# Norm borders reordered in a two-block transformer kernel: sums inside products, tiles ahead of additions, the last down tile by token halves

### What does this kernel compute?

```python
def rmsnorm(x, gain):
    xf = x.astype(jnp.float32)
    y = xf * lax.rsqrt(jnp.mean(xf * xf, axis=-1, keepdims=True) + EPS)
    return y.astype(x.dtype) * gain

# first block
xn = rmsnorm(h, norm_mix_g); proj = xn @ w_in          # forgetting attention and spatial gating follow
h = h + mix @ w_out                                    # border 1 is between this line
h = h + conv_ffn(rmsnorm(h, norm_ffn_g), w_up, conv_w, conv_b, w_down)   # and this one
x = rmsnorm(h, norm_final_g)                           # border 2: two norms in a row, then w_in of block 2
# second block
h = modulate(rmsnorm_2(x, g_attn_norm), sh_a, sc_a); proj = h @ w_in     # two attentions follow
x = x + g_a * (mixed @ w_out)                          # border 3 is between this line
h = modulate(rmsnorm_2(x, g_mlp_norm), sh_m, sc_m)     # and this one
x = x + g_m * ((silu(gate) * val) @ w_down)            # gate, val = causal_dwconv(h @ w_up)
```

### What does the change do?

At borders 1 and 3 the second half's root moves from tile 6 to tile 7, ScalarE's square of the third piece from in front of all tiles to tile 2, VectorE's addition of that square from tile 2 to tile 3, and the quarters of the next weight chunk from tiles 5, 7, 9, 11 to tiles 5, 8, 10, 12. At border 2 the four quarters of the last down tile run in the order (0,0), (0,1), (1,0), (1,1); the chunk that (0,1) needs is split in two parts (6 and 5 blocks of 128 columns); the next two weight chunks are split by quarters between the norm tiles, the first at tiles 1 to 4 and the second at tiles 9 to 12; the residual addition and the square of the second half move from tile 3 to tile 7; the second root moves from tile 7 to tile 8; two tile banks are used up to tile 12 before the third joins; and TensorE takes the second half's sums after five tiles in place of three.

```diff
--- before.py
+++ after.py
@@ -32,6 +32,7 @@
 
 CHUNK = 2048
 DOWN_CHUNK = KF // 2 * P
+DOWN_PART = 6 * P
 PAIR_COLS = CHUNK // KD
 N_ADA = 6 * D // P
 ADA_EARLY = 6
@@ -229,7 +230,7 @@
 
             s = Stage()
             s.tiles, s.third = tile_banks, third
-            s.second_root = KD - 2 if third == 6 else KD - 1
+            s.second_root = min(third + 1, KD)
             s.sq, s.acc, s.ss, s.rstd, s.tmp, s.hi, s.lo = sems(name, "sq", "acc", "ss", "rstd", "tmp", "hi", "lo")
             return s
 
@@ -247,7 +248,7 @@
             return s
 
         norm_mix, norm_ffn, norm_final, norm_attn2, norm_mlp2 = [
-            norm_stage(*x) for x in (("nmix", (6, 7, 0)), ("nffn",), ("nfin",), ("natt", (4, 5, 7), 4), ("nmlp",))]
+            norm_stage(*x) for x in (("nmix", (6, 7, 0)), ("nffn",), ("nfin",), ("natt", (4, 5, 7), KD + 4), ("nmlp",))]
         mod_done = sem("mod_done")
         res_out1, res_down1, res_out2, res_down2 = [residual_stage(x) for x in ("ro1", "rd1", "ro2", "rd2")]
         up1, up2 = up_stage("up1", "conv_w", "conv_b"), up_stage("up2", "conv_w2", "conv_b2")
@@ -467,7 +468,7 @@
                         ins = pool.tensor_tensor(wl[slot][:, part], raw[slot][:, part], wh[slot][:, part].bitcast(F32), ALU.subtract)
                     ins.then_inc(lo_done, 1)
 
-            def low_edge(n, quarter0):
+            def low_edge(n, quarter0, by_quarter=False):
 
                 slot, w = n % 2, chunk_width(n) // 4
                 for x in range(4):
@@ -477,6 +478,8 @@
                         pool.wait_ge(hi_done, n + 1)
                     part = slice(w * x, w * x + w)
                     ins = pool.tensor_tensor(wl[slot][:, part], raw[slot][:, part], wh[slot][:, part].bitcast(F32), ALU.subtract)
+                    if by_quarter and x < 3:
+                        ins.then_inc(lo_first, 1)
                 ins.then_inc(lo_done, 1)
 
             pool.memset(ones[:, :], 1.0).then_inc(setup1, 1)
@@ -526,8 +529,17 @@
             lows(BASE1["out"] + 2, BASE1["up"] + 1)
             low_edge(BASE1["up"] + 1, 0)
             lows(BASE1["up"] + 2, N1)
-            lows(N1, base, DOWN_CHUNK)
-            lows(base, base + 2)
+            lows(N1, base - 1, DOWN_CHUNK)
+            slot = (base - 1) % 2
+            for x, part in enumerate((slice(0, DOWN_PART), slice(DOWN_PART, DOWN_CHUNK))):
+                if x == 0:
+                    pool.wait_ge(hi_edge, 4)
+                else:
+                    pool.wait_ge(hi_done, base)
+                pool.tensor_tensor(wl[slot][:, part], raw[slot][:, part], wh[slot][:, part].bitcast(F32), ALU.subtract).then_inc(
+                    (lo_first, lo_done)[x], 1)
+            low_edge(base, 4, True)
+            low_edge(base + 1, 7)
             pool.wait_ge(res_down1.h, KD + 1)
             made = 0
 
@@ -556,7 +568,7 @@
             lows(base + 2, BASE2["mkv"])
             low_quarters(BASE2["mkv"], BASE2["out"] + 2)
             lows(BASE2["out"] + 2, BASE2["up"] + 1)
-            low_edge(BASE2["up"] + 1, 3)
+            low_edge(BASE2["up"] + 1, 10)
             lows(BASE2["up"] + 2, BASE2["down"])
             lows(BASE2["down"], N_CHUNKS, DOWN_CHUNK)
 
@@ -597,9 +609,9 @@
                 elif edge:
                     ins.then_inc(hi_edge, 1)
 
-            def quarters(n, used, value):
-
-                return {KD + x: lambda x=x: split_quarter(n, x, used, value) for x in range(4)}
+            def quarters(n, used, value, tiles):
+
+                return {tile: lambda x=x: split_quarter(n, x, used, value, True) for x, tile in enumerate(tiles)}
 
             def square(norm, m, ready, value, added, tokens=slice(0, T), room=SQUARES):
 
@@ -676,12 +688,10 @@
                 piece(res, norm, 0)
                 piece(res, norm, 1)
                 norm_rsqrt(norm, 0, eps_c)
-                piece(res, norm, 2)
 
             def after_out(res, norm, base):
 
-                return {4: lambda: piece(res, norm, 3)} | {
-                    5 + 2 * x: lambda x=x: split_quarter(base + KD // 2 - 1, x, res.mm, WHOLE + len(PIECES), True) for x in range(4)}
+                return {2: lambda: piece(res, norm, 2), 4: lambda: piece(res, norm, 3)} | quarters(base + KD // 2 - 1, res.mm, WHOLE + len(PIECES), (5, 8, 10, 12))
 
             def residual_down(res, norm, base, asides=()):
 
@@ -697,10 +707,17 @@
                     aside()
                     tile(2 + m, base + 2 * (2 + m))
                 m0 = 2 + len(asides)
-                with act.Fori(0, KD - 1 - m0) as i:
+                with act.Fori(0, KD - 1 - m0 - (norm is not None)) as i:
                     tile(i + m0, base + 2 * m0, i)
                 if norm is not None:
-                    split_next(base + 2 * KD - 2, res.mm, 2 * KD - 1)
+                    m = KD - 2
+                    split_next(base + 2 * m, res.mm, 2 * m + 1)
+                    n = base + 2 * m + 3
+                    act.wait_ge(res.mm, 2 * m + 2)
+                    act.wait_ge(landed[n % 2], 16 * (n // 2 + 1))
+                    act.activation(wh[n % 2][:, 0:DOWN_PART], raw[n % 2][:, 0:DOWN_PART], ACT.Copy).then_inc(hi_edge, 1)
+                    act.activation(wh[n % 2][:, DOWN_PART:DOWN_CHUNK], raw[n % 2][:, DOWN_PART:DOWN_CHUNK], ACT.Copy).then_inc(hi_done, 1)
+                    square(norm, m, res.h, m + 1, m + 1)
                     square(norm, KD - 1, res.h, KD, KD, half(0), DOWN_PIECES[0])
 
             def up(L, base):
@@ -875,7 +892,8 @@
             def last_half():
                 square(norm_final, KD - 1, res_down1.h, KD + 1, KD, half(1), DOWN_PIECES[1])
 
-            norm_high(norm_attn2, eps2_c, 0, {3: last_half} | quarters(N1 + N_DOWN - 1, res_down1.mm, 2 * KD + 1))
+            norm_high(norm_attn2, eps2_c, 0, {7: last_half} | quarters(N1 + N_DOWN - 2, res_down1.mm, 2 * KD, (1, 2, 3, 4))
+                      | quarters(N1 + N_DOWN - 1, res_down1.mm, 2 * KD + 1, (9, 10, 11, 12)))
             act.wait_ge(res_down1.h, KD + 1)
             load_rel(0, 0, 2)
             load_rel(1, 2, HEADS)
@@ -1080,7 +1098,7 @@
 
             def after_out(res, norm, gain):
 
-                return {0: lambda: piece_residual(res, gain, 2), 2: lambda: piece_square(norm, 2),
+                return {2: lambda: piece_residual(res, gain, 2), 3: lambda: piece_square(norm, 2),
                         4: lambda: piece_residual(res, gain, 3), 5: lambda: piece_square(norm, 3)}
 
             def residual_out(res, norm, gain, ada_too):
@@ -1133,7 +1151,7 @@
                 last_half(res, norm, 0)
 
             def last_half(res, norm, j):
-                add_residual(res, KD - 1, DOWN_PIECES[j], 2 * KD + j, None, half(j))
+                add_residual(res, KD - 1, DOWN_PIECES[j], 2 * KD - 1 + 2 * j, None, half(j))
                 add_weighted(KD - 1 + j, KD - 1, norm, half(j), DOWN_PIECES[j])
 
             def up(L, ada_too):
@@ -1377,7 +1395,7 @@
 
 
             dve.wait_ge(norm_final.acc, KD + 1)
-            norm_tiles(norm_attn2, lambda k: modA[:, 0, k:k + 1], lambda k: mod[:, 0, k:k + 1], {3: lambda: last_half(res_down1, norm_final, 1)})
+            norm_tiles(norm_attn2, lambda k: modA[:, 0, k:k + 1], lambda k: mod[:, 0, k:k + 1], {7: lambda: last_half(res_down1, norm_final, 1)})
 
             def lat_square_low(b, sq):
                 dve.wait_ge(head.hi, b + 1)
@@ -1519,13 +1537,17 @@
                     ins = split_product(out[:, tokens], weights(slot, a, a + P), inputs(k, tokens.start, tokens.stop), k == 0, k == KD - 1)
                 return ins
 
-            def normed_pair(banks, slot, mm, norm, aside, at=3):
+            def normed_pair(banks, slot, mm, norm, aside, at=3, quarter0=None):
 
 
                 for j in range(2):
                     for k in range(KD):
                         if j == 0 and k == at:
                             aside()
+                        if quarter0 is not None and j == 0 and k in (0, 2, 4):
+                            pe.wait_ge(lo_first, quarter0 + k // 2 + 1)
+                        if quarter0 is not None and j == 0 and k == 6:
+                            pe.wait_ge(lo_done, base + 1)
                         pe.wait_ge(norm.lo, KD * j + k + 1)
                         for e in range(2):
                             a = PAIR_COLS * k + P * e
@@ -1661,9 +1683,10 @@
                     two_tiles(i)
 
                 pe.wait_ge(ada_red, 2 * N_ADA)
-                for m, j, e in ((KD - 2, None, 0), (KD - 2, None, 1), (KD - 1, 1, 0), (KD - 1, 0, 0), (KD - 1, 0, 1), (KD - 1, 1, 1)):
+                for m, j, e in ((KD - 2, None, 0), (KD - 2, None, 1), (KD - 1, 0, 0), (KD - 1, 0, 1), (KD - 1, 1, 0), (KD - 1, 1, 1)):
                     n = base + 2 * m + e
-                    pe.wait_ge(lo_done, n + 1)
+                    if (j, e) != (0, 1):
+                        pe.wait_ge(lo_done, n + 1)
                     if m == KD - 2:
                         pe.wait_ge(res.h, m - 1)
```

(11 more changed lines are left out.)

### Where does the old version spend its time?

How to read it: one execution, slowest core, us unless ns; L and a number is a source line. 1 busy time by engine, 2 the same in 40 slices (tenths; PEclk the granted TensorE clock), 3 DMA queues, 4 the chain that set the end, 5 groups by cost and what they waited for, 6 DMA issues and landing times.

```text
span 1192.5 us, 16189 instructions
## 1 busy us (share of the span) xinstructions
PE 1174.2 (98%) x5996; PEld 963.5 (81%) x5996; DVE 592.2 (50%) x1158; ACT 507.7 (43%) x794; POOL 451.2 (38%) x170
## 2 busy tenths in 40 slices
PE   6999999999999999999999999999999999999998
PEld 6887778988888888888888767678888888888887
DVE  7255456877877773312565577835544334341000
ACT  6341562544344433322455585834534334432110
POOL 5353133443444344444453310314344334434442
PEclk9999999999999999999999999999999999999999
DMA  8233113455445542223243100112322232222222
GB/s 299 88 107 106 36 37 141 147 207 211 180 177 207 211 155 82 98 97 109 90 154 106 53 37 1 38 36 104 106 91 86 106 106 85 91 73 98 97 97 95
DMA packets 27794, 132.38 MB, mean 111 GB/s; under 512 B 3296, under 2 KB 6496, under 8 KB 18784
## 3 DMA queue, kind: packets, MB, share of 16 engines
q1 hardware_dynamic: 25856, 129.25, 30.4%
q10 hardware_dynamic: 1888, 2.46, 0.7%
HBM read 129.60 MB, written 2.10 MB: 110 GB/s over the span
## 4 chain that ended last, share of the span: by engine, by line
PE 95%; DVE 2%; ACT 1%; issue 1%; POOL 1%; DMA 0%; SPq 0%; DVEq 0%
PE psum L1504 86%; PE psum L1581 2%; PE psum L1569 2%; PE psum L1908 1%; PE psum L1994 1%; PE psum L1806 1%; DVE prob L1197 1%; DMA raw<-stream 0%; POOL wl L467 0%; ACT prob L656 0%; PE psum L1930 0%; PE psum L1771 0%; DVE prob L1215 0%; PE psum L1938 0%; DVE psum L1056 0%
## 5 line engine op out<-in xcount | busy, mean ns | idle before, releaser
L451 POOL TENSOR_TENSOR wl<-raw,wh 128x2048 fp32r<-128x2048 f32 (+2 forms) x92 | 378.4, 4113 | 535.2 <-ACT wh L579 293.7
L1504 PE MATMUL psum<-xh,wh 128*128 128x512 f32 (+1 forms) x1088 | 411.8, 379 | 12.8 <-POOL wl L503 9.3
L1504 PE MATMUL psum<-xh,wl 128*128 128x512 f32 (+1 forms) x1088 | 406.4, 374 | 0.0
L1504 PE MATMUL psum<-xl,wh 128*128 128x512 f32 (+1 forms) x1088 | 406.4, 374 | 0.0
L1504 PEld LDWEIGHTS psum<-xh,wh 128*128 128x128 f32 x1088 | 206.2, 190 | 54.6 <-POOL wl L503 9.2
L1504 PEld LDWEIGHTS psum<-xh,wl 128*128 128x128 f32 x1088 | 206.2, 190 | 35.5
L1504 PEld LDWEIGHTS psum<-xl,wh 128*128 128x128 f32 x1088 | 206.3, 190 | 35.2 <-issue 0.2
L1148 DVE SCALAR_TENSOR_TENSOR scratch<-psum,cols,scratch 128x511 f32<-128x511 f32 (+1 forms) x176 | 131.7, 748 | 196.2 <-ACT scratch L712 187.9
L579 ACT ACTIVATE wh<-raw 128x2048 fp32r<-128x2048 f32 (+1 forms) x52 | 91.1, 1752 | 258.2 <-PE psum L1504 258.2
L1504 PE MATMUL psum<-acth,wh 128*128 128x512 f32 (+1 forms) x374 | 141.2, 378 | 0.0
L1504 PE MATMUL psum<-acth,wl 128*128 128x512 f32 (+1 forms) x374 | 141.0, 377 | 0.0
(11 more groups left out here) (245 smaller groups left out, 1279.7 us busy)
## 6 DMA issues: line engine op xcount, KB each, us to landing
raw<-stream SPq DMA_DIRECT2D x70, 1024.0 KB, 4.8
ada_raw<-ada SPq DMA_DIRECT2D x48, 512.0 KB, 5.2
raw<-down SPq DMA_DIRECT2D x32, 704.0 KB, 4.0
raw<-stream SPq DMA_DIRECT2D x4, 512.0 KB, 4.6
outT<-h SPq DMA_DIRECT2D x8, 256.0 KB, 5.2
rel<-rel_tiles ACTq DMA_DIRECT2D x1, 1344.0 KB, 10.0
h<-xT SPq DMA_DIRECT2D x2, 512.0 KB, 5.9
h<-xT SPq DMA_DIRECT2D x1, 1024.0 KB, 9.8
```

The lines of the kernel that those rows point to most:

```text
L451: pool.tensor_tensor(wl[slot][:, 0:w], raw[slot][:, 0:w], wh[slot][:, 0:w].bitcast(F32), ALU.subtract).then_inc(lo_done, 1)
L1504: ins = pe.matmul(out, lhs[a], rhs[b], start=first and n == 0, stop=last and n == 2)
```

### What were the times without the change?

| | before |
|---|---|
| median of 3 runs | 1195.01 us (1194.2 to 1195.38) |
| profiled execution, its own time | 1194.61 us |
| its span | 1192.5 us |
| TensorE matmul busy | 1174.2 us, 98% |
| VectorE busy | 592.2 us, 50% |
| ScalarE busy | 507.7 us, 43% |
| GpSimd busy | 451.2 us, 38% |
| DMA, mean | 111 GB/s |

### Did it help?

New time over old: 0.9972, so close to no change.

The changed kernel takes 1191.03 us (median of 10 runs, 1190.79 to 1191.93) where the kernel before, in the same series, takes 1194.3 us (10 runs, 1193.97 to 1195.38): 3.27 us less, a ratio of 0.9972 with a 95% interval of 0.9963 to 0.9982. The profiled execution took 1191.68 us with a span of 1189.6 us.

A forecast was written before the change was run, and what follows sets the result against it. TensorE, busy 98% of the span, was taken as the bound. After the first down product 2.0 - 0.4 = 1.6 us, plus 0.3 at the other borders: 1195.0 - 1.9 = 1193.1 us, 8 in 10 between 1191.6 and 1195.0.

The forecast's parts named there:

- At most these 2.7 us: Whole kernel: TensorE's five reported waits on norm tiles, 2.4 and 0.3 us, cap the gain, besides a little start-up.
- The 0.50 and 1.47 us at the border after the first down product: Waits before tiles one and three: finishing half 0 4.0 us earlier covers the first, the later addition the second; 2.0 us.
- The weight quarters keep pace: After the first down product: next chunk's low parts take 1.16 us a quarter, each feeding two tiles, 1.4 us of products.
- The charge of 0.4 us for the second token half: After the first down product: small waits from ScalarE carrying quarters between tiles and tile buffers kept longer, estimated 0.4 us.
- The rival: After the first down product: later weights or second sum wait about 1 us longer than the 2.0 removed; 1196 us; slower: 0.07.
- The other two borders: 0.3 us: Borders 1 and 3: of 0.7 us waits, 0.3 gained; root's wait moves one tile on, DVE's work is only reordered.

### Why was the prediction wrong?

The forecast was 1.9 us of gain, 1193.1 us with a range of 1191.6 to 1195.0, and a chance of 0.36 for faster by more than 0.2%. Measured were 1191.03 us against 1194.3, that is 3.27 us less, a ratio of 0.9972. The direction held; the size and the range did not. 0.7 us of the miss is the base: the forecast subtracted from 1195.01 us, a median of three runs, where ten runs gave 1194.3. Counted as a gain, the range ran from 0 to 3.4 us and 3.27 lies inside it, so the range was missed by the base. The other 1.4 us are missing from the sum: 1.6 us were forecast for the border after the first block's down product, where the traces have 2.06, and 0.3 us for the other two borders, where they have 1.26.

**The main cause of the gain.** At the border after the first block's down product TensorE no longer waits for norm tiles. Before, it waited 0.50 us for the first tile and 1.47 us for the third. After, it goes from the last down product to the first norm product in 0.12 us and finds every tile of the first token half ready. The stretch of this border is 2.06 us shorter, of 3.32 us in all: about 2.6 us are gained in the first token half and 0.57 us paid in the second. It takes two edits at once: computing the last down tile by token halves, so that the tiles get a lead of 5.0 us, and keeping VectorE from spending that lead in the wait for the second half's addition. With the half order kept and the addition put back at tile 3, the kernel took 1193.15 us and this border gained nothing (0.1 us longer than where it was not touched at all). With the addition late alone, on the kernel before (with the two tile banks and the later root and sums that go with it), it took 1196.25 us where the kernel before, beside it, took 1194.4, and this border was 1.8 us longer.

**"At most these 2.7 us" (the ceiling), wrong.** The forecast took the reported waits of TensorE on norm tiles, 2.4 and 0.3 us, as nearly all that could be won; 3.32 us were won, after 0.57 us had been paid. A product's record lasts 0.28 us, while the next starts 0.12 us after it; a start that is up to 0.16 us late therefore leaves no idle time, and a wait that is reported counts only from the end of the record. At the border after the first down product the list had 0.50 and 1.47 us, and the starts show 2.5 us lost in the first three tiles. At the border after the first block's attention it had 0.26 us, and the starts show 0.59. After the change, four tiles in a row lose 0.6 us with no line in the wait list at all. The Trainium skill, "Perfetto Trace Analysis", section "Tensor Engine Instruction (MATMUL, LD_WEIGHTS)", says that the end time of TensorE's instructions is an estimate of the profiler and not an observation. The trace agrees: the records of 0.28 us overlap at 0.12 us from start to start.

**The 0.50 and 1.47 us at the border after the first down product, right in mechanism, and wrong in being two separate terms.** The forecast gave the first to the earlier half and the second to the later addition. In each of the two runs just told the wait that was meant did go, and as much or more came back elsewhere: with the early half alone at the third tile and from tile 7 on, with the late addition alone at the sums. The first half's sum came 4.0 us earlier, counted from the start of the last down tile (9.71 against 13.68 us), as computed from 33 products.

**The weight quarters keep pace, right.** The next chunk's low parts took 5.07 us in four quarters, 1.27 us each where 1.16 was forecast, and no product waited for them.

**The charge of 0.4 us for the second token half, near.** That half took 0.57 us longer than before. Whether the two tile banks or the weight quarters beside the tiles cost it, no run separates.

**The rival, that late weights or a late second sum become a wait of about 1 us more than is removed, did not come true.** In the changed kernel no reported wait at a border is left. Without the lead it did come: the sums then cost TensorE a wait of 1.27 us (the kernel of 1196.25 us).

**"The other two borders: 0.3 us", wrong, and the largest miss in the sum: 1.26 us were gained there.** With these two borders changed alone the kernel took 1193.05 us against 1194.4. The step that failed says that the second root's wait only moves one tile on and that VectorE does the same work in another order. It overlooked that the addition of the third piece to the residual stream (the second token half of the last output tile but one) no longer stands in front of all tiles: it waits for a product of TensorE, and the first scaling stood behind it though its root was ready. With that addition put back in front, 0.27 and 0.45 us were lost again at the two borders (1191.78 us). With the root back at tile 6 instead, 0.50 and 0.15 us were lost (1191.67 us). At the first of the two borders the root's wait had not moved, it had vanished: with the root at tile 6 ScalarE idles 0.71 us for the sum, the high part of tile 6 stands behind the root though its input is ready, and TensorE waits 0.26 us; with the root at tile 7 the tiles come without a gap. At the other border the step was half right: of the 0.40 us that tile 6 came sooner, more than half was lost again at the next tiles.

What stays open: the timed differences of the last two variants, about 0.7 us each, are within the measurement's interval, so their split rests on one trace each. No run takes out the weight quarters, the two tile banks or the later second root at the border after the first down product one by one.

### What carries over to other kernels?

At a border where one engine makes tiles for another, count the lead: how far the tiles are ahead when the consumer starts, and what in the maker's order waits for the consumer's own earlier work. Here an earlier start alone was worth nothing, the removal of that wait alone cost time, and together they paid. Put what waits for something still running behind work that is ready, and take the ceiling of such a gain from the spacing of the starts, not from the list of waits.

### What did the runs show that was not expected?

- Delaying the second half's addition without a lead cost 1.85 us: the sums that hang on it became a wait of 1.27 us in the middle of TensorE's products, and the second half's root and tiles moved with them.
- Two tile banks set a pace of their own. In the kernel before with the addition late, where banks alternate up to tile 12, tiles 1 to 4 came 0.91 us apart with no weight quarter beside them and ScalarE idle for 0.44 us between its high parts; from tile 13 on, with the third bank, they came 0.78 us apart. In the changed kernel, with two banks and a quarter beside each tile (0.62 us of ScalarE), the pace at tiles 9 to 11 was the same 0.91 us.
- What a kernel left alone kept its length from profile to profile. The stretch between the second and the third border took 172.77 to 172.80 us in all seven kernels, and the third border's stretch 400.86 to 400.91 us in the three kernels that have it changed and 401.59 and 401.60 us in the two that have it as before. That is what lets differences of 0.1 to 0.5 us be read from single traces.
